# The RWKV-7 mixer of a two-layer trunk: chunk matrices as folded 64-column blocks and pairs of 64x64 tiles

## What was changed

The two diagonal 64x64 blocks of a matrix are stored side by side in 64 columns: rows 0 to 63 hold the first, rows 64 to 127 the second. Each 128x128 product of the inversion becomes two products of 64x64, one on rows 0 to 63 and one on rows 64 to 127, written one after the other. All five blocks of a direction go through the levels together, as three sets in turn; the running matrix and its transpose lie in one tile, so that one VectorE instruction adds to both. The transposes to token order and the product of `ak` with the values are put between the levels ("side"), with ScalarE copying them out. The masks are folded into the same form once at the start. The outputs of a direction are folded in the same manner; the recurrence keeps its steps. Code of the diff that only names tiles or sizes is left out; removed lines are shown for the transposes alone.

```diff
--- PE queue: the inversion
-        transposes(20, 0, S("rw_tt"))
-        transposes(22, 3, S("rw_tt"))
-        pe.wait_ge(S("rw_tf"), at("rw_tf", l, 2 * (d + 1)))
...
+        def first(s_):
+            if s_ == 2:
+                pe.wait_ge(S("rw_lm"), at("rw_lm", l, 3 * d + 1))
+            for j, c in enumerate(RW_SETS[s_]):
+                for kind in range(3):
+                    for p, e, cc in quarters:
+                        cols = slice(c * P + 64 * cc, c * P + 64 * cc + 64)
+                        a_, b_, k_ = (slot(x_ + p)[rows[e], cols] for x_ in (18, 20, 22))
+                        left, right = ((b_, a_), (a_, b_), (k_, a_))[kind]
+                        last = mm(rw_first(s_, kind)[rows[cc], e, 2 * j + p], left, right,
+                                  start=True, stop=True)
+            last.then_inc(S("rw_l"), 1)
+        def products(s_, lev):
+            n = len(RW_SETS[s_])
+            if lev:
+                pe.wait_ge(S("rw_tu"), at("rw_tu", l, rw_turn(d, s_, lev - 1)))
+            else:
+                pe.wait_ge(S("rw_lm"), at("rw_lm", l, 3 * d + s_ + 1))
+            lt, tu, out = rw_mat(RW_LT, s_), rw_tu(s_), rw_ps(RW_BANK[s_], 256 * n)
+            for i in range(HEADS * n):
+                for r_ in rows:
+                    last = mm(out[r_, i], lt[r_, i], tu[r_, i], start=True, stop=True)
+            last.then_inc(S("rw_p"), 1)
+        def nexts(s_, lev):
+            n = len(RW_SETS[s_])
+            pe.wait_ge(S("rw_pm"), at("rw_pm", l, rw_turn(d, s_, lev)))
+            pp, tu, out = rw_mat(RW_PP, s_), rw_tu(s_), rw_ps(RW_BANK[s_], 512 * n)
+            for i in range(HEADS * n):
+                u = HEADS * n + i
+                if lev < 4:
+                    for r_ in rows:
+                        mm(out[r_, i], tu[r_, u], pp[r_, i], start=True, stop=True)
+                for r_ in rows:
+                    last = mm(out[r_, u], pp[r_, i], tu[r_, u], start=True, stop=True)
+            last.then_inc(S("rw_n"), 1)
+        def side(k):
+            kind, c = divmod(k, NT)
+            if k >= 3:
+                pe.wait_ge(S("rw_sidef"), at("rw_sidef", l, RW_SIDE * d + k - 2))
+            bank = 5 + k % 3
+            if kind < 3:
                 for p in range(2):
+                    last = pe.transpose(ps[:, bank, p * P:(p + 1) * P],
+                                        slot((18, 20, 22)[kind] + p)[:, c * P:(c + 1) * P], ident)
+            else:
+                ak = rw_mat(RW_AK, c // 2)
+                for p, e, cc in quarters:
+                    hc = slice(64 * (2 * p + e), 64 * (2 * p + e) + 64)
+                    last = mm(ps[rows[cc], bank, hc], ak[rows[cc], rw_at(c, e, p)], vtok[rows[cc], c, hc],
+                              start=True, stop=True)
+            last.then_inc(S("rw_side"), 1)
+        for s_ in range(3):
+            first(s_)
+        for lev in range(5):
+            for s_ in range(3):
+                products(s_, lev)
+            side(4 * lev)
+            side(4 * lev + 1)
+            nexts(0, lev)
+            side(4 * lev + 2)
+            nexts(1, lev)
+            side(4 * lev + 3)
+            nexts(2, lev)
+        pe.wait_ge(S("rw_sidef"), at("rw_sidef", l, RW_SIDE * (d + 1)))
+        for s_ in range(3):
+            pe.wait_ge(S("rw_tu"), at("rw_tu", l, rw_turn(d, s_, 4)))
+            for j, c in enumerate(RW_SETS[s_]):
+                for p, e, cc in quarters:
                     h = 2 * p + e
+                    bank = RW_BANK[s_] if cc == 0 else (RW_BANK[s_] + 1, 7)[s_ == 2]
+                    col = (2 * j + p) * 64
+                    last = mm(ps[rows[e], bank, col:col + 64], atok[rows[cc], c, 64 * h:64 * h + 64],
+                              rw_uu(c, e, p)[rows[cc]], start=True, stop=True)
+            last.then_inc(S("rw_gt"), 1)
+        pe.wait_ge(S("rw_gtf"), at("rw_gtf", l, 3 * (d + 1)))
...
--- PE queue: the outputs of a direction
+            for p in range(2):
+                for x_ in (20, 22):
+                    for e in range(2):
+                        for cc in range(2):
+                            cols = slice(c * P + 64 * cc, c * P + 64 * cc + 64)
+                            at_ = (x_ - 20) * 64 + 64 * p
+                            last = mm(ps[rows[cc], e, at_:at_ + 64], slot(x_ + p)[rows[e], cols],
+                                      slot(24 + p)[rows[e], cols], start=True, stop=True)
             last.then_inc(S("rw_r"), 1)
         pe.wait_ge(S("rw_hd"), at("rw_hd", l, d + 1))
         within(0)
         for c in range(NT):
             n = NT * d + c
+            bank = 2 + 3 * (c % 2)
+            if c >= 2:
+                pe.wait_ge(S("rw_yf"), at("rw_yf", l, n - 1))
+            for p, e, cc in quarters:
+                t0 = c * P + 64 * cc
+                mm(ps[rows[e], bank + 2, 128 * p + 64 * cc:128 * p + 64 * cc + 64], hin[rows[e], 2 * c + cc, p],
+                   slot(24 + p)[rows[e], t0:t0 + 64], start=True, stop=True)
+            pe.wait_ge(S("rw_rm"), at("rw_rm", l, n + 1))
             if c + 1 < NT:
                 within(c + 1)
+            seen = slot(52 + c % 2)[:, 0:512].rearrange("p (e k s t) -> p e k s t", e=2, k=2, s=2)
+            for p in range(2):
+                for k, tok_ in enumerate((sa, vtok)):
+                    for e in range(2):
+                        for cc in range(2):
+                            h = 2 * p + e
+                            last = mm(ps[rows[e], bank + cc, 64 * p:64 * p + 64], tok_[rows[cc], c, 64 * h:64 * h + 64],
+                                      seen[rows[cc], e, k, p], start=(k == 0), stop=(k == 1))
             last.then_inc(S("rw_y"), 1)
...
--- ACT queue
+        for k in range(RW_SIDE):
+            kind, c = divmod(k, NT)
+            sc.wait_ge(S("rw_side"), at("rw_side", l, RW_SIDE * d + k + 1))
+            copy(tok((RW_AT, 30, 32, 12)[kind])[:, c], ps[:, 5 + k % 3, 0:256]).then_inc(S("rw_sidef"), 1)
+        for s_ in range(3):
+            n = len(RW_SETS[s_])
+            sc.wait_ge(S("rw_gt"), at("rw_gt", l, 3 * d + s_ + 1))
+            for cc in range(2):
+                bank = RW_BANK[s_] if cc == 0 else (RW_BANK[s_] + 1, 7)[s_ == 2]
+                last = copy(gt[:, 4 * s_:4 * s_ + 2 * n, cc], rw_ps(bank, 128 * n))
+            last.then_inc(S("rw_gtf"), 1)
...
--- DVE queue: once, before the layers
+def fold_masks():
+    lev = C(C_LEV, 14 * P).rearrange("p (d n t) -> p d n t", d=2, t=P)
+    both = W[:, 50 * T:50 * T + 7 * P].rearrange("p (n t) -> p n t", t=P)
+    chunk = C(C_STR, 4 * P).rearrange("p (n t) -> p n t", t=P)
+    low, high = slice(0, 64), slice(64, P)
+    tt(both, lev[:, 0], lev[:, 1], ALU.add)
+    ve.drain()
+    tt(C(C_TRI), C(C_STR), lev[:, 0, 0], ALU.add)
+    cp(lev[high, 1, 1:7, low], lev[high, 1, 1:7, high])
+    ve.drain()
+    cp(lev[low, 1, 1:7, high], lev[low, 0, 1:7, low])
+    cp(lev[high, 1, 1:7, high], lev[high, 0, 1:7, high])
+    cp(chunk[high, :, low], chunk[high, :, high])
+    ve.drain()
+    cp(lev[:, 0], both)
+    cp(C(C_EYE, 64)[low], ident[low, low])
+    cp(C(C_EYE, 64)[high], ident[high, high])
...
--- DVE queue: the inversion
+        for s_ in range(3):
+            n = HEADS * len(RW_SETS[s_])
+            b0, b1, b2 = (rw_first(s_, kind) for kind in range(3))
+            lt, tu = rw_mat(RW_LT, s_), rw_tu(s_)
+            of = lambda ap: ap.rearrange("p (e x) t -> p e x t", e=2)
+            each = lambda mask: mask[:, None, None, :].to_broadcast([P, 2, n // 2, RW_CHUNK])
+            ve.wait_ge(S("rw_l"), at("rw_l", l, 3 * d + s_ + 1))
+            tt(of(lt), b0, each(strict), ALU.mult)
+            tt(of(rw_mat(RW_AK, s_)), b2, each(strict), ALU.mult)
+            tt(of(tu[:, 0:n]), b1, each(level(1 - d, 0)), ALU.mult)
             ve.drain()
+            tt(tu[:, n:2 * n], lt, over(level(d, 0), n), ALU.mult)
+            ve.drain()
+            tt(tu, tu, over(eye, 2 * n), ALU.add).then_inc(S("rw_lm"), 1)
+        for lev in range(5):
+            for s_ in range(3):
+                n = HEADS * len(RW_SETS[s_])
+                ve.wait_ge(S("rw_p"), at("rw_p", l, rw_turn(d, s_, lev)))
+                tt(rw_mat(RW_PP, s_), rw_ps(RW_BANK[s_], 64 * n), over(level(1 - d, lev + 1), n), ALU.mult
+                   ).then_inc(S("rw_pm"), 1)
+            ve.drain()
+            for s_ in range(3):
+                n = HEADS * len(RW_SETS[s_])
+                a = 0 if lev < 4 else n
+                ve.wait_ge(S("rw_n"), at("rw_n", l, rw_turn(d, s_, lev)))
+                tu = rw_tu(s_)[:, a:]
+                tt(tu, tu, rw_ps(RW_BANK[s_], 128 * n)[:, a:], ALU.add).then_inc(S("rw_tu"), 1)
+        ve.drain()
...
--- DVE queue: the outputs of a direction
             ve.wait_ge(S("rw_r"), at("rw_r", l, NT * d + c + 1))
+            tt(slot(52 + c % 2)[:, 0:512].rearrange("p (e x t) -> p e x t", e=2, t=RW_CHUNK),
+               ps[:, 0:2, 0:256].rearrange("p e (x t) -> p e x t", t=RW_CHUNK),
```

(165 more changed lines are left out.)

29 lines of the change are left out of this document (2 added, 27 removed).

## The computation

```python
def rwkv_scan(r, decay, k, v, kk, a, s0):
    def step(S, inp):
        rt, wt, kt, vt, kkt, at = inp
        sa = jnp.einsum('bhvk,bhk->bhv', S, -kkt)
        S = S * wt[:, :, None, :] + sa[..., None] * (kkt * at)[:, :, None, :] + vt[..., None] * kt[:, :, None, :]
        return S, jnp.einsum('bhvk,bhk->bhv', S, rt)
...
```

## Baseline

| what | value |
|---|---|
| median of 3 runs (lowest to highest) | 3734.43 us (3728.66 to 3734.49) |
| profiled execution, its own time | 3727.95 us |
| its span in the trace | 3726.3 us |
| TensorE matmul busy | 3095.6 us (83%) |
| VectorE busy | 1773.6 us (48%) |
| ScalarE busy | 1085.6 us (29%) |
| chain that ended last: PE, DVE, ACT, DMA | 77%, 12%, 5%, 2% of the span |
| mean granted TensorE clock | 0.847 of full |

### Its profile

The page is one execution under the profiler, slowest core; times in us unless marked ns, Lnnn a source line. Parts: engine busy times, 40 slices in busy tenths (PEclk is TensorE's granted clock), DMA queues, the critical chain, the costliest instruction groups (busy, mean ns, idle before and its releaser), DMA issues.

```text
span 3726.3 us, 45551 instructions
## 1 busy us (share of the span) xinstructions
PE 3095.6 (83%) x19483; PEld 2664.2 (71%) x19483; DVE 1773.6 (48%) x2384; ACT 1085.6 (29%) x1295; POOL 41.1 (1%) x44
## 2 busy tenths in 40 slices
PE   7789889487677879999879889577678839999995
PEld 5589858376566779987679857466566827888884
DVE  6622734553533432210132635553543347888886
ACT  6521115200100231110031015300100236777773
POOL 0000000000000010000000000000000010000001
PEclk9999569786876889999989669776777869999997
DMA  9811000000000132221111000000000029999995
GB/s 350 313 57 68 12 3 1 0 1 1 1 1 2 71 141 72 74 68 57 56 46 68 24 3 1 1 1 1 1 1 1 2 89 363 398 399 398 393 393 201
DMA packets 63336, 385.09 MB, mean 103 GB/s; under 512 B 6640, under 2 KB 12976, under 8 KB 22064
## 3 DMA queue, kind: packets, MB, share of 16 engines
q1 hardware_dynamic: 53296, 343.95, 24.0%
q0 software_dynamic: 5328, 19.40, 1.4%
q10 hardware_dynamic: 4528, 19.06, 1.3%
HBM read 356.01 MB, written 26.38 MB: 103 GB/s over the span
## 4 chain that ended last, share of the span: by engine, by line
PE 77%; DVE 12%; ACT 5%; DMA 2%; DVEq 2%; issue 1%; POOL 0%; ACTq 0%; SPq 0%; POOLq 0%
PE ps L458 14%; PE ps L1020 10%; PE ps L462 7%; PE ps L946 5%; PE ps L1024 5%; PE ps L603 3%; PE ps L820 3%; PE ps L811 2%; PE ps L819 2%; PE ps L699 2%; PE ps L710 2%; DMA ring<-stream_d 1%; ACT hi_r L1088 1%; DVE raw_r L1476 1%; PE ps L521 1%
## 5 line engine op out<-in xcount | busy, mean ns | idle before, releaser
L1088 ACT ACTIVATE work<-ps 128x512 f32<-128x512 f32 (+8 forms) x451 | 195.8, 471 | 1384.7 <-PE ps L833 497.0
L458 PE MATMUL ps<-work_r,work_r 128*128 128x320 f32 x3328 | 520.6, 315 | 84.7 <-DVE work_r L1502 84.7
L458 PEld LDWEIGHTS ps<-work_r,work_r 128*128 128x128 f32 x3328 | 501.9, 192 | 86.6 <-ACT work_r L1088 44.2
L1020 PE MATMUL ps<-hi_r,sw_r 128*128 128x512 f32 x1632 | 397.4, 396 | 17.7 <-ACT hi_r L1088 10.8
L1020 PEld LDWEIGHTS ps<-hi_r,sw_r 128*128 128x128 f32 x1632 | 309.2, 191 | 82.2 <-issue 18.4
L1088 ACT ACTIVATE hi_r<-ring 128x2048 fp32r<-128x2048 f32 x152 | 284.6, 1906 | 81.2 <-PE ps L1024 55.8
L462 PE MATMUL ps<-work_r,work_r 128*128 128x320 f32 x1664 | 260.9, 309 | 0.0
L2001 DVE TENSOR_TENSOR raw_r<-ring,hi_r 128x2048 fp32r<-128x2048 f32 x104 | 233.6, 2288 | 38.0 <-ACT hi_r L1088 38.0
L462 PEld LDWEIGHTS ps<-work_r,work_r 128*128 128x128 f32 x1664 | 248.3, 188 | 0.0
L2001 DVE TENSOR_TENSOR raw_r<-work,hi_r 128x2048 fp32r<-128x2048 f32 x100 | 224.7, 2288 | 35.4 <-ACT hi_r L1088 35.3
L1088 ACT ACTIVATE hi_r<-work 128x2048 fp32r<-128x2048 f32 x100 | 186.2, 1910 | 68.2 <-PE ps L1024 64.9
(11 more groups left out here) (324 smaller groups left out, 4385.8 us busy)
## 6 DMA issues: line engine op xcount, KB each, us to landing
ring<-stream_d SPq DMA_DIRECT2D x217, 1024.0 KB, 6.2
work<-stream_d SPq DMA_DIRECT2D x100, 1024.0 KB, 8.6
moe_x<-work POOLq DMA_DIRECT2D x17, 512.0 KB, 4.8
work<-moe_x SPq DMA_DIRECT2D x17, 512.0 KB, 10.0
moe_y<-work ACTq DMA_DIRECT2D x17, 512.0 KB, 7.9
sw<-sw_d ACTq DMA_DIRECT2D x2, 2336.0 KB, 9.8
x<-x_in ACTq DMA_DIRECT2D x1, 2560.0 KB, 11.6
y<-x SPq DMA_DIRECT2D x5, 512.0 KB, 3.5
```

What stands on the lines that cost most here:

```text
L458: mm(out, stat(hi, k), mov(x_, k, i), start=(k == 0 and x_ == 0), stop=False)
L1020: mm(ps[:, bank, :], a[:, k * P:(k + 1) * P], moving(w_, k), start=(k == 0 and a is hi), stop=False)
L1088: return act(dst, src, ACT.Copy)
```

## Forecast, written ahead of the run

TensorE was taken to bound the inversion, with waits on VectorE between. Inversion 33 us shorter in each of four directions gives -132 us, mask folding costs about 5: 3734 - 127, about 3607 us, range 3480 to 3690.

## Timing with the edit

Run time went down by 13.0%.

The changed kernel takes 3252.42 us (3249.95 to 3254.49, four runs) against 3734.46 us before: a ratio of 0.8703, 95% interval 0.8673 to 0.8733, or 482 us less. The profiled execution after took 3250.48 us, with a span of 3248.8 us.

The account below looks back on a forecast made before the run.

Parts of the forecast that it names:

- two small passes cost what one large one did: Inversion: a 64x64 pass takes about 0.055 us, a 128x128 one 0.115, no overlap assumed, so TensorE's work stays.
- the waits: Inversion: three sets in turn hide VectorE's adds, about 5 us a level against some 15 of TensorE; 33 us less.
- the rows' borders: Profile stretches used: one direction's inversion runs from 744 to 880 us, 136 us; recurrence 44 us, outputs 26 us.
- recurrence and outputs stay within a few us: Stages after the inversion: recurrence at 44 us and outputs at 26 us a direction hardly change.
- The rival with the low clock: Inversion: small tiles keep the clock at 0.50, passes 91 to 182 us, kernel about 3920 us; chance of slower 0.11.
- start and tail: Inversion: a cold start of some 10 us and a tail of 2 us, counted in its predicted 103 us.
- the main sum: Whole kernel: inversion 103 us in place of 136, four directions -132 us, mask folding about 5; 3734 - 127, about 3607 us.
- The rival with overlap: Inversion: a pair's two tiles run at the same time, some 35 us more saved a direction, about 3465 us; no chance given.

## Afterwards

### Why the prediction was wrong

The forecast was 3607 us, within 3480 to 3690; measured were 3252.42 us. The direction was right, and the gain of 482 us was nearly four times the 127 us forecast.

**The step that failed: "two small passes cost what one large one did".** The prediction took 0.055 us for a 64x64 pass and assumed that neighbours on different tiles do not overlap, since eight such passes on record in the recurrence took 0.69 us. That row was set beside 128x128 passes from a stretch at full clock without regard to its own clock, and in the recurrence the granted clock is 0.50. At that clock a 64x64 pass whose neighbours lie on the same tile takes 107 ns, as the changed kernel shows once its matmuls are ordered so; eight of them would take 1.06 us (seven times 107 ns, and 0.31 us for the last one). The 0.69 us on record come to (0.69 - 0.31) / 7 = 54 ns a pass: its passes, which take turns between two halves of the columns, already overlapped two by two, and were read as proof of the opposite. By luck 0.055 us is close to what a pass on one tile takes at full clock, 58 ns: the low clock and the overlap of that row cancelled. What the sum had wrong was the cost of a pair, which it took as two of these, where the changed kernel runs the pair in the time of one, 29 ns a pass.

**The main cause of the measured outcome** is that two matmuls on different 64x64 tiles, issued one after the other, run at the same time, and that the granted clock rises to 1.00 with them. With nothing changed but the order, so that neighbours share a tile, the kernel took 3520.46 us: 268 us of the gain gone, over half. The pass went from 29 to 107 ns, and the granted clock in the levels from 1.00 to 0.50 while TensorE was busy without a gap. The two effects were parted by turning the order in the first product of each level alone. The clock in the levels after the first was still 1.00, the kernel took 3278.49 us, 26 us more, and a pass on one tile took 58 ns against 29. If the other level passes, 720 in a direction, cost those 29 ns more as well (an estimate; no run has them apart at full clock), the lost overlap would be some 27 us in a direction, about 110 us in all, and the clock the remaining 160 us or so.

**Right: the waits.** The prediction took 33 us a direction out of the inversion for waits that three sets in turn would hide. TensorE's idle time there fell from 34.2 to 4.4 us, and with one set after the other again the kernel took 3349.75 us, 97 us more, or 24 us a direction (in its first inversion about two thirds of the loss is idle time, the rest busy time at a lower clock). The kernel that the forecast described, with the sets in turn but no overlap within the pairs, is nearest to the one with the order alone turned: 3520.46 us, 87 us under the forecast of 3607. Its inversion took 123.8 us in place of 149.7, so it gained 26 us a direction, of the 33 forecast; most of what else it gained came from the outputs, the recurrence and the operands, which the forecast left out. With the order and the sets both taken back the kernel took 3631.13 us, and that this lies near 3607 is chance: its inversion gained nothing (149.0 us).

**Wrong in size: the rows' borders.** The prediction ended the inversion at 880 us and called it 136 us; the first pass of the recurrence comes at 893.9 us. The inversion took 149.7 us and the recurrence 29.9, not 44. That hid 14 us of each direction from the part that the change shortens.

**Wrong: "recurrence and outputs stay within a few us".** The outputs were folded too and fell from 26.4 to 11.0 us a direction, 15.4 us four times, with 400 passes in place of 240; the recurrence fell by 5.0 us. The transposes that left the building of the operands gave another 5.2 us.

**The rival with the low clock** (small tiles keep it at 0.50, about 3920 us) was a real mechanism in the wrong place. It came about when neighbours shared a tile, and then the inversion took 123.8 us, still under the 149.7 us of before. The rival's 46 us a direction set 182 us of passes against 136 and left out the 12 us of start and tail that the main sum has.

**The rival with overlap** (3465 us) had the right cause and fell 213 us short. It halved the small passes, but kept the border at 880 us and left the outputs as they were. Its inversion would have been 68 us (the 103 us of the main sum less 35), against 55.9 measured.

### What to carry to other kernels

Where a matrix is block-diagonal, cut the matmuls to the blocks and issue neighbours on different rows and columns of the array: here the order alone was worth 268 us. Before a pass time is carried from one stage to another, read the granted clock of the stretch it comes from; a time at 0.50 set beside one at 1.00 turned the evidence upside down. What a faster TensorE pays depends on what runs between its passes: pairs brought only 53 us in the kernel before, where VectorE's instructions and the order of the sets had stayed and VectorE was busier than TensorE (8.67 against 7.65 of 10 us).

### What the runs showed that was not expected

The granted clock followed the order of the matmuls. With each set's matmuls on rows 0 to 63 first and those on rows 64 to 127 after, it stayed at 0.50 for about 100 us in which TensorE was busy in 10.00 of every 10 us; with the same matmuls as neighbouring pairs it was 1.00 in the 40 us from 760 us on, and with only 400 of 1120 passes apart it was 1.00 as well. So a busy share near 1 in the trace did not tell which clock was granted. Why the clock stays low with one tile at work at a time is not shown.

Four tiles overlap more than two. In the kernel after, the last product ahead of the recurrence (L895) goes round all four quarters of the array, at a granted clock of 1.00:

```profile
795.83 1.40 PE L895 MATMUL ps<-work 64*64 64x64 f32 x80
```

With 0.22 us for the last pass, (1.40 - 0.22) / 79 is 15 ns a pass, half of the 29 ns of the levels' pairs.
